# Weight chunks loaded in pairs into a ring of four, in a two-layer trunk with gathered experts

## The edit

From the first even place at which a chunk is used in round 0 or later (chunk 24 of 176), chunks are loaded two at a time. The host lays the two chunks of a pair side by side in a further input, `wtwo`, in order of use, so that each partition's part of a pair is 8 KB in one piece. A pair fills one half of the ring (slots 0 and 1, or 2 and 3). Its transfer waits until both chunks that lay in that half have been used, and signals on the semaphore of the half's first slot, for which TensorE waits at either chunk.

```diff
+BY_TWO = next(n for n in range(0, len(WEIGHTS), 2) if n >= NSLOT and WROUND[n] >= 0)
+
+def landed_with(n):
+    return n if n < BY_TWO else n - n % 2
...
+            def load_two(n):
+                for x in (n, n + 1):
+                    before = WEIGHTS[x - NSLOT]
+                    sp.wait_ge(s[before[0]], before[1] + 1)
+                at = n % NSLOT
+                sp.dma_start(wring[:, at:at + 2, :, :], wtwo[(n - BY_TWO) // 2]).then_inc(w_arrived[at], 16)
...
-                if WROUND[n] < 0:
+                if n < BY_TWO:
                     load(n)
...
-                for n in range(NSLOT, len(WEIGHTS)):
+                for n in range(BY_TWO, len(WEIGHTS), 2):
                     if WROUND[n] == r:
-                        load(n)
+                        load_two(n)
...
                 n = WSLOT[stream, count]
                 if half == 0:
-                    pe.wait_ge(w_arrived[n % NSLOT], 16 * (n // NSLOT + 1))
+                    at = landed_with(n)
+                    pe.wait_ge(w_arrived[at % NSLOT], 16 * (at // NSLOT + 1))
...
+    order = np.array([x[2] for x in WEIGHTS[BY_TWO:]]).reshape(-1, 2)
+    wtwo = wall[order].transpose(0, 2, 1, 3, 4)
```

More of the change, by code:

```diff
@@ L308, in upto, with trunk @@
             self.due = math.inf if step is None else self.slot(self.start + step)
-def trunk(nc, xT, wall, glu_w, s5_b, s5_bt, s5_c, small, uv_tab, out):
+def trunk(nc, xT, wall, wtwo, glu_w, s5_b, s5_bt, s5_c, small, uv_tab, out):
     ctx = ExitStack()
@@ L2542, in host_layout @@
     return {
-        "xT": rows(f["x"][0].T, DC), "wall": wall, "glu_w": rows(f["s5_glu_w"][0], 4),
+        "xT": rows(f["x"][0].T, DC), "wall": wall, "wtwo": wtwo, "glu_w": rows(f["s5_glu_w"][0], 4),
         "s5_b": b.reshape(P, 2, 4, P), "s5_bt": b.reshape(P, 2, 4, P).transpose(3, 1, 2, 0), "s5_c": c.reshape(P, 2, ST, 32), "small": small,
```

## The computation

```python
for layer in range(2):
    hn = rmsnorm(h, norm_mix_w[layer])
    if layer == 0:   # gated linear recurrence (HGRN2) and a state-space mixer (S5)
        mixed = concat([hgrn2(hn @ ev_in_w), s5(hn @ ev_in_w)]) @ ev_out_w
    else:            # gated delta net
        mixed = gated_deltanet(hn @ od_in_w) @ od_out_w
    h = h + mixed
    h = h + peer_ffn(rmsnorm(h, norm_ffn_w[layer]), ...)
return rmsnorm(h, norm_out_w)

def peer_ffn(x, w_q, keys, u_tab, v_tab):
    q = x @ w_q                              # 8 heads, two halves of 128
    # top 16 of 128 keys per half, then top 16 of the 256 sums: 16 experts per head
    act = gelu(einsum('td,tkd->tk', x, u_tab[expert_id]))
    return einsum('tk,tkd->td', gate * act, v_tab[expert_id])
```

## Where the time went without the edit

| | |
|---|---|
| time, median of 3 runs (lowest to highest) | 3047.94 us (3042.84 to 3049.48) |
| the profiled execution's own time | 3046.03 us |
| its span | 3044.3 us |
| PE / DVE / ACT / POOL busy | 70% / 73% / 46% / 38% of the span |
| DMA over the span | 1185.28 MB, mean 389 GB/s |
| chain that ended last | DMA 42%, PE 28%, DVE 10%, ACT 8% |

### Its profile

How to read it: one execution, slowest core, us unless ns; L and a number is a source line. 1 busy time by engine, 2 the same in 40 slices (tenths; PEclk the granted TensorE clock), 3 DMA queues, 4 the chain that set the end, 5 groups by cost and what they waited for, 6 DMA issues and landing times.

```text
span 3044.3 us, 39021 instructions
## 1 busy us (share of the span) xinstructions
PE 2125.8 (70%) x13544; PEld 1281.3 (42%) x13544; DVE 2207.9 (73%) x6054; ACT 1399.7 (46%) x3425; POOL 1161.1 (38%) x1041
## 2 busy tenths in 40 slices
PE   7989877773667788777866888877675654453334
PEld 6876554440335456455543655545442421120001
DVE  8766888767666878777666678878866766767674
ACT  3434555433224766684333487757432422242222
POOL 0013344434343434444343344443435434343342
PEclk8989887785788899898887899989887866575555
DMA  6239999999999999999999999999999999999996
GB/s 220 70 136 417 419 419 413 412 419 421 420 419 392 420 397 419 412 373 403 418 420 420 388 403 419 419 407 386 421 416 420 421 421 420 421 421 422 421 421 269
DMA packets 182422, 1185.28 MB, mean 389 GB/s; under 512 B 19664, under 2 KB 25808, under 8 KB 50896
## 3 DMA queue, kind: packets, MB, share of 16 engines
q0 software_dynamic: 147456, 1073.81, 85.6%
q1 hardware_dynamic: 34768, 108.98, 9.2%
HBM read 1180.61 MB, written 2.10 MB: 389 GB/s over the span
## 4 chain that ended last, share of the span: by engine, by line
DMA 42%; PE 28%; DVE 10%; ACT 8%; issue 6%; POOL 5%; another core or an unknown queue 1%; SPq 0%; POOLq 0%; ACTq 0%; DVEq 0%
DMA arena<-uv_tab,cols 41%; PE ps L805 7%; PE xps L728 6%; POOL arena L685 5%; DVE arena L2274 4%; PE ps L728 3%; ACT L1507 2%; PE xps L1191 2%; ACT scr L1507 2%; ACT scr L1511 1%; PE ps L780 1%; PE xps L1242 1%; PE xps L1265 1%; DVE arena L2359 1%
## 5 line engine op out<-in xcount | busy, mean ns | idle before, releaser
L685 POOL DMA_INDIRECT arena<-uv_tab,cols x1024 | 1156.9, 1130 | 1833.1 <-PE ps L805 1269.0
L2274 DVE CUSTOM_DVE_ANT_0 arena<-arena 128x1024 f32<-128x1024 f32 x1024 | 1251.7, 1223 | 665.2 <-DMA arena<-uv_tab,cols 635.1
L805 PE MATMUL ps<-arena,scr 128*32 128x512 f32 x4096 | 720.1, 782 | 670.2 <-ACT scr L1511 624.9
L1507 ACT ACTIVATE scr<-sel,cols 128x32 f32<-128x32 f32 x1024 | 272.8, 314 | 1090.2 <-DVE cols L2274 1066.5
L805 PEld LDWEIGHTS ps<-arena,scr 128*32 128x32 f32 x4096 | 93.0, 121 | 997.0 <-ACT scr L1511 868.6
L728 PE MATMUL xps<-arena,wring 128*128 128x256 f32 x1600 | 401.9, 402 | 8.2 <-DVE arena L2420 4.2
L728 PEld LDWEIGHTS xps<-arena,wring 128*128 128x128 f32 x1600 | 308.9, 200 | 102.5 <-issue 46.7
L728 PE MATMUL ps<-arena,wring 128*128 128x256 f32 x1152 | 291.3, 411 | 12.1 <-ACT arena L1472 6.2
L1511 ACT ACTIVATE scr<-scr,cols 128x32 f32<-128x32 f32 x1024 | 273.0, 313 | 16.6
L728 PEld LDWEIGHTS ps<-arena,wring 128*128 128x128 f32 x1152 | 233.6, 207 | 93.4 <-issue 39.5
L1507 ACT ACT_TABLE_LOAD x154 | 197.6, 1283 | 2.7
(11 more groups left out here) (454 smaller groups left out, 2721.5 us busy)
## 6 DMA issues: line engine op xcount, KB each, us to landing
wring<-wall SPq DMA_DIRECT2D x176, 512.0 KB
arena<-uv_tab,cols POOLq DMA_INDIRECT x1024
arena<-wall SPq DMA_DIRECT2D x16, 512.0 KB, 9.1
h<-xT SPq DMA_DIRECT2D x2, 1024.0 KB, 10.1
arena<-glu_w SPq DMA_DIRECT2D x2, 1024.0 KB
out<-arena SPq DMA_DIRECT2D x3, 512.0 KB
arena<-s_b SPq DMA_DIRECT2D x1, 512.0 KB, 9.5
arena<-s_bt SPq DMA_DIRECT2D x1, 512.0 KB, 10.1
```

What stands on the lines that cost most here:

```text
L685: pool.indirect_dma_start(out=whole_row(at), out_offset=None, in_=uv_tab, in_offset=bass.IndirectOffsetOnAxis(ap=ids[g % 2][:, k:k + 1], a ...
L805: mm = pe.matmul(ps[4 + half][32 * c:32 * c + 32, :], wdiag[:, b % PAIRS, j, :], pair_row(at + j, 1)[:, T * half:T * half + T], start=(g % ...
L1507: m = act.activation(wdiag[:, b % PAIRS, n % 2, :], place, ACT.Gelu, scale=dots[g % 2][:, n:n + 1])
L2274: dve.tensor_tensor_reduce(u, u, xrep[:, block_of(k), :], 1.0, 0.0, ALU.mult, ALU.add, dots[g % 2][:, k:k + 1]).then_inc(s["dot_done"], 1)
```

## On the chip

Run time stayed within half a per cent, up by 0.15%.

The kernel takes 3050.73 us with the change (median of 20 runs, 3044.98 to 3057.72), against 3045.96 us before (20 runs, 3042.65 to 3053.17): a ratio of 1.0015, with a 95% interval from 1.0008 to 1.0021. It became slower, by 4.8 us of the medians. The profiled execution of after took 3046.34 us, near the quick end of its runs, so its trace shows less of the loss than most runs have. All ratios here are of runs in the fast state: one run in the slow state, of 3086.23 us at a granted clock of 0.722 instead of some 0.80, among those of the kernel with pairs from round 6 on, is left out of its ratio.

A forecast was written before the change was run, and what follows sets the result against it. The prediction took the DMA engines to bound the kernel nearly everywhere the change acts. From 3,048 us it took off 8 us of transfer overhead and added 1 us for the shorter lead: about 3,041 us, range 3,024 to 3,062.

The forecast's parts named there:

- the DMA engines bound the kernel nearly everywhere: Where the change acts, DMA engines were taken as the limit, at 411 to 416 GB/s in stretches full of weights.
- From 400 us on they are busy throughout: The claim that the DMA engines never idle after 400 us, with the rate hardly leaving 421 GB/s.
- The saving: Transfer overhead on 79.7 MB of ring chunks: 205 us at 389 GB/s, 193 at 412; 12 us at most, 8 counted.
- The cost of the shorter lead: Ring loads: a pair waits until both chunks of its half are used; mostly hidden behind gathers, charged 1 us for 76 pairs.
- Two chunks stand ready while 1 MB travels: The lead assumed in the weight ring: only two chunks are ready while a pair is loaded.
- The row under that cost: Profile row: TensorE sat 89 us in 93 gaps of about 1 us ahead of ring products, some perhaps waits for weights.
- The way to the other side: Output and mixer bursts: TensorE waits some 2 us for half the pairs, gathers starve; about 3,080 us; slower given 0.26.
- The range: Whole kernel: 3,024 to 3,062 us around 3,041; faster 0.47, within 0.2% 0.27, slower 0.26.

## Looking back

### Why the prediction was wrong

The main cause of the measured loss is one pair out of 76, that of chunks 32 and 33 in round 1. With this pair alone loaded singly and the other 75 left as the change has them, the kernel took 3041.63 us, 0.9977 of before (interval 0.9967 to 0.9987), where the change on the same chip took 3050.32 us.

- **That the DMA engines bound the kernel nearly everywhere** was right in the main, and is why the loss counts. In the stretches that the forecast was read from they are busy throughout, at 411 to 421 GB/s, and no stretch there moved faster with the change, so a hole is not made up in them. In the change 230 to 300 us moved at 375 instead of 418 GB/s, which is 7.2 us. "From 400 us on they are busy throughout" was too strong: from 2000 to 2100 us the kernel before moved 384 GB/s at a DMA share of 0.96. A delay may shrink where there is such room: with the later departures but the old transfers the gathers were 7.3 us behind before at the end of the round with the hole and 2.5 us at the end. Where they caught up is not shown.
- **The saving, forecast as 8 us from the rates of the two queues,** was about right, as far as the runs show it. The hardware queue's share of the DMA engines' time fell from 9.2% to 9.0% of the span, 6 us, and with the later departures but the old transfers it was 9.3%. With the late pair taken apart the kernel is 7 us under before by the ratio (4 to 10; 5.7 us by the medians), and with pairs from round 6 on alone 4 us (1 to 7). That the larger transfers and nothing else make these 7 us is not shown: no kernel had its departures with the old transfers. The Trainium skill ("DMA: Bandwidth & Descriptors", Rules for kernel authors) wants at least 1 MiB in each DMA for the highest bandwidth. The direction agrees with the traces here: doubling 512 KB to 1 MB made the queue's share smaller, by a fiftieth.
- **The cost of the shorter lead, forecast as 1 us over all pairs since gathers in flight would hide it,** is the step that failed. By the medians the one pair alone cost 8.7 us, the difference between the change and the kernel with that pair apart. The forecast spread the cost over 76 pairs and asked what a little delay does, where it should have looked for the one pair that has almost no lead. "Two chunks stand ready while 1 MB travels" holds only if chunks are finished in the order in which the list has them. Chunk 29 is listed before 30 and 31 but its second half is multiplied after both, so its slot came free about 1 us ahead of the need of chunk 32. The single chunk 32 needed only the slot of chunk 28 and had left at 257.30; the pair left at 275.28, its first product came at 284.30, and for 8.1 us of that TensorE did nothing. The Trainium skill ("DMA: Bandwidth & Descriptors", Rules for kernel authors) also says to issue the DMA early and to wait on its semaphore late. This trace agrees: the pair left 18 us later than the single chunk, for a second slot that chunk 32 did not need.
- **The row under that cost was misread.** The forecast took 89 us of gaps of about 1 us ahead of ring products for idle time of TensorE, some of it perhaps waits for weights. All but 0.7 us of it is idle time ahead of weight loads into the array, which overlap the products. Before the change TensorE's products lost at most that 0.7 us to the ring; with it, it waited 15.4 us in eight places, 8.1 of them at the one pair. Smaller waits of that kind were left in the kernel with that pair apart too, 7.9 us in all, and it was still faster than before.
- **Why the gathers did not hide it**: the gathers' ring of that stage has eight slots. With value products stuck behind the weights in TensorE's order, GpSimd issued no gather from 277.77 to 292.54, and what was in flight ran out: from 285 to 295 us the rate was 158 GB/s, against 422 before, where a gap of 10.3 us between gathers was covered. The last of the 16 gathers of that round went out 8.6 us later than before.
- **The way to the other side** named the right chain (TensorE waits for weights, values stand behind, gather slots fill, the DMA engines idle) but as 38 small waits in bursts of output and mixer chunks, for 3,080 us. The cost lay in one long wait, in a projection stretch where query and projection chunks mix.
- **The range** held, 3050.73 us in 3,024 to 3,062, but by its width and not by the mechanism: the forecast was a gain, and the saving that it counted was there and was outweighed.

Two things stay open. With the change's waits but the old 512 KB transfers TensorE waited 7.6 us at the same place and the kernel came out at 1.0011 (1.0001 to 1.0020), so the later departure by itself makes most of the wait; why the hole in the transfers was then only 4.0 us was not found. And the profiled execution of the change lost 8.8 us in round 1 and had won back all but 0.9 us by the last gather, while the median run of the change is 4.8 us slower than before (3.0 us on the chip of the other kernels); what won it back, and where the slower executions win back less, is in no trace.

### What to carry to other kernels

Before two loads are joined into one that waits for both of their slots, look at when each slot is really released, in the consumer's own order, and not at the order of the list: the joined load leaves with the later of the two and is needed with the earlier. The cost here was not a small delay on every pair but nearly the whole time from issue to landing on the one pair whose second slot came free just before it was needed. In a kernel bound by its transfers, check that pair against the depth of the other stream: here 10.3 us without a new gather were covered by what was in flight and 14.8 us were not, and loading that pair apart kept the gain of the rest.

### What was not expected of the hardware

Half the bytes did not land in half the time. Beside gathers that fill the DMA engines, the 1 MB pair took 9.0 us from issue to first product (275.28 to 284.30); chunk 33 as 512 KB, with the pair apart, took 8.2 us (275.15 to 283.31). TensorE stood waiting at the end of both. In both cases a further pair of 1 MB left on the same queue 0.4 us later, so neither is the time of a load by itself.
